# First turn, branch gates, head norm and row stage of a decoder step reordered

## The diff under test

Start: the first sample's 16 pages are loaded ahead of the modulation weights and turned first; SiLU runs ahead of the compression matrices' loads, which have semaphores of their own; the bias is summed in four column groups inside the first turn.

```diff
+                for r in range(N_PAGES // PG):
+                    pages(0, r, True)
+                ada(0, 0, True)
+                sp.dma_start(w1[:, 1, :, :], A["cmp_v_w1"][0].rearrange("s d e -> d s e")).then_inc(s_wv, 16)
+                ada(0, 1, True)
+                ada(0, 2, True)
+                for r in range(N_PAGES // PG):
+                    pages(1, r)
+                for i in range(3, 6):
+                    ada(0, i)
+                for i in range(3):
+                    ada(1, i)
...
+                        for s in range(CB):
+                            j = s % 4
+                            ins = pe.matmul(k.bank[7][32 * j:32 * j + 1, i * P:(i + 1) * P], peT[:, i, s:s + 1], w1[:, i, s, :],
+                                            start=(s < 4), stop=(s >= CB - 4))
...
+                def first_turn():
+                    pages(0, 0, N_PAGES)
+                    for i in range(2):
+                        pe.wait_ge(s_pc[i], N_PAGES // 2)
+                    pe.wait_ge(s_wk, 16)
+                    compress_hidden(k, pe, NCS, w1, past, s_pre, (0,))
+                    chunk(0, 0)
+                    turned(0, 0)
+                    pe_bias()
+                    chunk(0, 1)
+                    turned(0, 1)
+                    compress_hidden(k, pe, NCS, w1, past, s_pre, (1,))
+                    pages(1, 0, 3)
+                    chunk(0, 2)
+                    turned(0, 2)
+                    pe.wait_ge(s_pe1, 3)
+                    pe.wait_ge(s_sil, 2)
+                    compress_out(k, pe, NCS, w2, sil, s_out)
```

```diff
+                    for t in range(KT):
+                        j = t % 4
+                        ins = pe.matmul(bank[4][32 * j:32 * j + 32, 0:NT], wg[:, t, :], hT[:, t, 0:NT], start=(t < 4),
+                                        stop=(t >= KT - 4))
...
                     for i, (at, n) in enumerate(ROWS):
-                        for t in range(KT):
-                            ins = pe.matmul(bank[4 + i][0:n, 0:NG], hT[:, t, at:at + n], wg[:, t, :], start=(t == 0),
-                                            stop=(t == KT - 1))
-                        ins.then_inc(s_g, 1)
+                        ins = pe.matmul(bank[5][0:n, 32 * i:32 * i + 32], low[0][:, at:at + n], k.stack[:, :], start=True, stop=True)
```

```diff
+                for i, (a, b) in enumerate(((A["cmp_k_w1"], A["cmp_k_w2"]), (A["cmp_v_w1"], A["cmp_v_w2"]))):
+                    sp.dma_start(k.c_w2[:, i, :], b[0]).then_inc(k.s_c_w, 16)
+                    if i:
+                        sp.wait_ge(k.s_state_out, 16 * (NB + 1))
+                    sp.dma_start(k.c_w1[i], a[0].rearrange("s d e -> d s e")).then_inc(k.s_c_w, 16)
...
                 for t in range(RT):
-                    dve.wait_ge(s_m, t + 1)
-                    dve.scalar_tensor_tensor(out=k.y[:, t, :], in0=k.bank[t % 4][:, 0:NT], scalar=-1.0 / 64,
-                                             in1=k.y[:, t, :], op0=ALU.mult, op1=ALU.add).then_inc(s_c, 1)
-                    dve.wait_ge(s_c, t + 1)
-                    dve.tensor_tensor(sq[:, t, :], k.y[:, t, :], k.y[:, t, :], ALU.mult).then_inc(s_q, 1)
-                dve.wait_ge(s_r, RT)
-                step(dve.reciprocal(sd[:, :, :], sd[:, :, :]))
-                step(dve.tensor_tensor(k.y, k.y, sd[:, :, :], ALU.mult))
+                    dve.wait_ge(s_q, t + 1)
+                    dve.scalar_tensor_tensor(out=k.y[:, t, :], in0=k.bank[t % 4][:, 0:NT], scalar=k.par[:, C_LNW + t:C_LNW + t + 1],
+                                             in1=k.g[:, t, :], op0=ALU.mult, op1=ALU.mult).then_inc(s_g, 1)
+                for t in range(4):
+                    bonus_gated(t)
+                dve.wait_ge(s_r, 1)
+                dve.reciprocal(root, root).then_inc(s_i, 1)
+                for t in range(4, RT):
+                    bonus_gated(t)
+                dve.wait_ge(s_g, RT)
+                dve.wait_ge(s_a, RT)
                 for t in range(RT):
...
+                    dve.wait_ge(s_b, t + 1)
+                    dve.tensor_tensor(k.y[:, t, :], k.y[:, t, :], k.bank[5 + t % 3][:, 0:NT], ALU.mult).then_inc(s_w, 1)
+                    dve.wait_ge(s_w, t + 1)
+                    dve.tensor_tensor(k.mixT[:, RT + t, :], k.bonus[:, t, :], k.y[:, t, :], ALU.add)
```

```diff
+                pe.wait_ge(k.s_c_w, 16 * 4)
+                chunks = k.pT[:, :, :].rearrange("p a n -> p (a n)")
+                for i in range(2):
+                    for s in range(CB):
+                        j, at = s % 2, (CMP_T + 2 * i) * NT + s
+                        ins = pe.matmul(k.bank[7 - i][64 * j:64 * j + NC2, 0:P], chunks[:, at:at + CS * (NC2 - 1) + 1:CS],
+                                        w1[i][:, s, :], start=(s < 2), stop=(s >= CB - 2))
+                    ins.then_inc(s_pre, 1)
+                for m in range(6):
+                    turned(m)
+                pe.wait_ge(s_part, 2)
+                for i in range(2):
+                    ins = pe.matmul(k.bank[7][:, 64 * i:64 * i + NC2], part[:, i, :], both[:, :], start=True, stop=True)
+                ins.then_inc(s_sum, 1)
+                for m in range(6, 3 * len(ROWS)):
+                    turned(m)
```

More of the change, by code:

```diff
@@ L170, in _ @@
                 sp.wait_ge(s_tab, 16)
[L172 to L200, removed]
@@ L201, in _, with ada, pages @@
-                turn(0, True)
-                with sp.Fori(1, NB) as b:
+                def ada(b, i, fresh=False):
+                    n = b * 2 * PER + i
+                    if not fresh:
+                        sp.wait_ge(s_half, n - RING + 1)
+                    hf = i % 2
+                    col = (b * PER + i // 2) * CH
+                    sp.dma_start(w[i % RING][:, :, :], w_view[:, hf * HK:(hf + 1) * HK, bass.ds(col, CH)])\
+                        .then_inc(s_w[i % RING], 16)
+                def pages(b, r, fresh=False):
+                    if not fresh:
+                        sp.wait_ge(s_t, (b - 1) * N_PAGES + PG * (r + 1))
+                    for j in range(PG):
+                        page = sp.value_load(table[0:1, bass.ds(b * N_PAGES + r * PG + j, 1)], min_val=0,
+                                             max_val=A["cache_cmp_kv"].shape[1] - 1)
+                        sp.dma_start(raw[r][:, j, :], A["cache_cmp_kv"][0, bass.ds(page, 1)]
+                                     .rearrange("o s kv g d -> (o s) (kv g d)")).then_inc(s_raw[r], 16)
@@ new lines, in turn @@
+                def turn(b, last):
+                    ada(b, 3)
+                    ada(b, 4)
+                    if last:
+                        ada(b, 5)
+                        return
+                    pages(b + 1, 0)
+                    pages(b + 1, 1)
+                    ada(b, 5)
+                    ada(b + 1, 0)
+                    pages(b + 1, 2)
+                    pages(b + 1, 3)
+                    ada(b + 1, 1)
+                    ada(b + 1, 2)
+                with sp.Fori(1, NB - 1) as b:
@@ L203, in _ @@
                     turn(b, False)
+                turn(NB - 1, True)
                 sp.wait_ge(s_kv, 2 * NB)
@@ L276, in _, with pe_bias @@
                 ins.then_inc(s_cT, 1)
[L277 to L286, removed]
-                pe.wait_ge(s_ready, 3)
-                pe.wait_ge(s_pe1, 2)
+                pe.wait_ge(s_ready, 3)
+                def pe_bias():
+                    pe.wait_ge(s_wl, 16 * 4)
+                    pe.wait_ge(s_wk, 16)
+                    pe.wait_ge(s_wv, 16)
+                    for i in range(2):
+                        ins = pe.transpose(k.bank[6][:, i * CB:(i + 1) * CB], pe_rows[:, i, :], k.ident[0:CB, 0:CB])
+                    ins.then_inc(s_pe0, 1)
+                    pe.wait_ge(s_pe1, 1)
+                    for i in range(2):
[3 more added lines that the diff above has]
+                                            start=(s < 4), stop=(s >= CB - 4))
+                    ins.then_inc(s_pe0, 1)
+                    pe.wait_ge(s_pe1, 2)
+                    for i in range(2):
+                        ins = pe.matmul(k.bank[6][:, i:i + 1], bias_part[:, i * P:(i + 1) * P], k.ones[:, 0:1], start=True, stop=True)
+                    ins.then_inc(s_pe0, 1)
                 def chunk(b, r):
@@ L317, in pages, with turn @@
                         ins.then_inc(s_t, 1)
-                def turn(b, first, last):
+                past = lambda i, s: xt[:, 2 * i:2 * i + 2, s % CS, s // CS:s // CS + NCS]
+                def first_turn():
+                    pages(0, 0, N_PAGES)
+                    for i in range(2):
+                        pe.wait_ge(s_pc[i], N_PAGES // 2)
+                    pe.wait_ge(s_wk, 16)
+                    compress_hidden(k, pe, NCS, w1, past, s_pre, (0,))
[11 more added lines that the diff above has]
+                    compress_out(k, pe, NCS, w2, sil, s_out)
+                def turn(b, last):
                     chunk(b, 0)
@@ L328, in turn @@
```

(99 more changed lines are left out.)

175 lines of the change are left out of this document (84 added, 91 removed).

## The program it belongs to

```python
def compress_blocks(rows, w1, pe, w2):        # 32 rows x 128 -> one compressed row, stride 16
    ...
    pre = jnp.einsum('pd,pde->e', pe, w1)     # the bias
    for i in range(r):
        pre = pre + jnp.einsum('bcpgd,pde->bcge', ch[:, i:i + nc], w1[i * CMP_STRIDE:(i + 1) * CMP_STRIDE])
    return jnp.einsum('bcge,ef->bcgf', jax.nn.silu(pre), w2)
...
    mod = jax.nn.silu(c) @ lp['w_ada'] + lp['b_ada']              # start, beside the past pages' compression
    gates = jax.nn.sigmoid(proj[..., GATE_OFF:IN_WIDTH].astype(jnp.float32)).reshape(B, T, 3, G, HPG, 1)
...
    mu = jnp.mean(y, axis=-1, keepdims=True)                      # head norm, heads of 64
    var = jnp.mean(jnp.square(y - mu), axis=-1, keepdims=True)
    y = ((y - mu) * lax.rsqrt(var + GN_EPS)).reshape(B, T, RWKV_WIDTH) * lp['ln_x_w'] + lp['ln_x_b']
    ...
    return (y + bonus) * g, S_T
```

## Where the time went without the edit

| what | value |
|---|---|
| measured, median of 3 | 2762.85 us (2758.69 to 2765.48) |
| profiled execution | 2760.75 us, span 2758.9 us |
| TensorE busy | 2374.0 us (86%) |
| VectorE busy | 751.4 us (27%) |
| ScalarE busy | 315.6 us (11%) |
| mean granted clock of TensorE | 0.914 |

### Profiler output for the unedited kernel

How to read it: one execution, slowest core, us unless ns; L and a number is a source line. 1 busy time by engine, 2 the same in 40 slices (tenths; PEclk the granted TensorE clock), 3 DMA queues, 4 the chain that set the end, 5 groups by cost and what they waited for, 6 DMA issues and landing times. The chain is left out here.

```text
span 2758.9 us, 49010 instructions
## 1 busy us (share of the span) xinstructions
PE 2374.0 (86%) x21123; PEld 1733.4 (63%) x21123; DVE 751.4 (27%) x2030; ACT 315.6 (11%) x716; POOL 70.1 (3%) x119
## 2 busy tenths in 40 slices
PE   5999999499999967774876897799999999999996
PEld 4677677377777857753754576556665665666563
DVE  0211111320123044436465213411122121112215
ACT  0100110101210000010332101110001011000011
POOL 0000000000000000000112001000000000000000
PEclk9999999699999977676698898899999999999998
DMA  5888885343334430012747612899999999999991
GB/s 219 316 324 314 304 337 200 127 111 100 114 122 136 105 131 5 5 32 69 172 155 291 239 61 104 334 425 425 426 416 426 421 424 426 417 421 426 421 422 44
DMA packets 205116, 687.57 MB, mean 249 GB/s; under 512 B 38986, under 2 KB 85019, under 8 KB 165371
## 3 DMA queue, kind: packets, MB, share of 16 engines
q1 hardware_dynamic: 194706, 640.42, 59.6%
q0 software_dynamic: 7056, 38.29, 4.2%
q10 hardware_dynamic: 3220, 6.86, 0.6%
HBM read 687.09 MB, written 19.86 MB: 256 GB/s over the span
## 5 line engine op out<-in xcount | busy, mean ns | idle before, releaser
L2540 PE MATMUL bank<-sb_gate_w,sb_x_picked 128*64 128x256 f32 x2048 | 331.0, 388 | 52.5 <-DMA sb_up_w<-in_w_up_dram 52.5
L588 PE MATMUL bank<-sb_hT,sb_w_in 128*128 128x296 f32 (+1 forms) x1408 | 356.5, 413 | 14.7 <-PEq L471 14.7
L588 PEld LDWEIGHTS bank<-sb_hT,sb_w_in 128*128 128x128 f32 x1408 | 269.0, 192 | 97.3 <-issue 19.2
L2540 PE MATMUL bank<-sb_up_w,sb_x_picked 128*64 128x256 f32 x2048 | 330.0, 387 | 0.0
L2540 PEld LDWEIGHTS bank<-sb_gate_w,sb_x_picked 128*64 128x64 f32 x2048 | 175.6, 140 | 124.2 <-issue 79.8
L2565 PE MATMUL bank<-sb_down_w,sb_hiddenT 128*64 128x512 f32 x1024 | 226.8, 594 | 9.0 <-ACT sb_x_picked L2622 9.0
L397 PE MATMUL bank<-sb_cmp_xT,sb_cmp_w 128*128 128x254 f32 x1024 | 223.4, 379 | 6.7 <-ACT sb_cmp_xT L213 5.8
L397 PEld LDWEIGHTS bank<-sb_cmp_xT,sb_cmp_w 128*128 128x128 f32 x1024 | 193.2, 190 | 39.0 <-ACT sb_cmp_xT L213 8.4
L2540 PEld LDWEIGHTS bank<-sb_up_w,sb_x_picked 128*64 128x64 f32 x2048 | 179.4, 140 | 48.5
L2692 DVE TENSOR_TENSOR sb_hidden<-sb_hidden,bank 128x256 f32<-128x256 f32 x32 | 13.5, 421 | 679.9 <-ACT sb_hidden L2630 679.9
L2565 PEld LDWEIGHTS bank<-sb_down_w,sb_hiddenT 128*64 128x64 f32 x1024 | 84.2, 137 | 128.9 <-issue 115.3
(11 more groups left out here) (549 smaller groups left out, 2482.9 us busy)
## 6 DMA issues: line engine op xcount, KB each, us to landing
sb_gate_w<-in_w_gate_dram SPq DMA_DIRECT2D x64, 2048.0 KB, 16.6
sb_up_w<-in_w_up_dram SPq DMA_DIRECT2D x64, 2048.0 KB, 21.2
sb_down_w<-in_w_down_dram SPq DMA_DIRECT2D x64, 2048.0 KB, 16.6
sb_w_ada<-in_w_ada_dram SPq DMA_DIRECT2D x48, 2048.0 KB, 10.9
sb_w_in<-in_w_in_dram SPq DMA_DIRECT2D x22, 2048.0 KB, 8.2
sb_cmp_raw<-in_cache_cmp_kv_dram SPq DMA_DIRECT2D x128, 256.0 KB, 7.7
sb_sample_kv<-in_w_out_dram SPq DMA_DIRECT2D x16, 1024.0 KB, 10.8
sb_sample_kv<-in_state_win_kv_dram SPq DMA_DIRECT2D x8, 1024.0 KB, 15.1
```

The costliest lines, as they stand in the source:

```text
L588: ins = pe.matmul(bank[j % 4][:, 0:wide], ch[:, t, j % 2 * P:(j % 2 + 1) * P], hT[:, t, 0:wide], start=(t == 0), stop=(t == KT - 1))
L2540: ins = pe.matmul(bank[b][64 * half:64 * half + 64, col:col + 256], x[:, t, b * 64:b * 64 + 64], w[i][:, t % CK, half * 256:half * 256 + 256],
```

## Timing with the edit

The kernel now needs 2.7% less time.

The changed kernel takes 2689.32 us (median of 4 runs, 2675.34 to 2695.26) against 2764.16 us (median of 4, 2758.69 to 2766.17): ratio 0.9725, 95% interval 0.9685 to 0.9765. A second set of runs gave 2685.72 against 2766.41 us, ratio 0.9726 (0.9694 to 0.9758). The profiled execution of the changed kernel took 2690.35 us, span 2688.6 us.

A forecast was written before the change was run, and what follows sets the result against it. The prediction took TensorE's order of work, not the weight queues, to set the time in three places. Savings of 25 + 8 + 16 + 24 = 73 us turn 2762.85 into 2690 us, 8 in 10 between 2672 and 2715.

The forecast's parts named there:

- Start, forecast 25: Start, up to the compressed keys: new order and bias over four column groups bring first keys from 122.1 to about 95; some 25 us saved.
- let the DMA queue set the first turn: Start: at 316 GB/s the 25 MB up to the sixth modulation half land at about 85 us, first keys at about 95.
- The later turns keep their length: Start: the turns after the first stay as long as before, 52.8 us a turn.
- Gates, forecast 8: Gates: 96 short matmuls from 932.2 to 943.5 us become 32 of 288 columns, needing 3 to 4; 8 us saved.
- Head norm, forecast 16: Head norm: VectorE's reciprocal falls from 14.55 us to 1.82 on 288 columns; norm 19 instead of 35.7, 16 us saved.
- its 3 us for waiting between engines: Head norm: about 3 us of latency, counted within the new norm's 19 us.
- Row stage, forecast 24: Row stage: matrices load inside the norm and the compression gets shorter; rows take 25 instead of 49, 24 us saved.
- about 14 by two groups side by side: Row stage: compression as 128 matmuls of 128 columns, two side by side, takes about 14 us instead of 27.51.
- where the forecast had 10: Row stage: table work of 9 us and the transposes run beside and after the compression, 10 us.
- bound by its weight loads: Row stage: the old compression's 27.51 us at half clock are set by weight loads.
- The stages behind are only shifted: Stages behind the changed ones: they only move in time, so the savings sum to 73 us.
- The ways to the slower side: Strongest: first turn waits for matrices behind pages, and strided weight loads are several times slower than 190 ns; 2775 us, slower 0.02.

## Review

### Why the prediction was right

The forecast was 2690 us in a range of 2672 to 2715; measured were 2689.32 us against 2764.16 before, and 2685.72 against 2766.41 in a second set of runs.

**The main cause, shown.** Four stages got shorter, by 78.1 us in the traces: the row stage from 49.6 to 18.9 us, the start from 491.8 to 467.8, the head norm from 35.9 to 21.7, the gates with the last tiles from 41.9 to 32.7. The first three were shown by undoing a part. With the loads of the compression matrices put back into the row stage it took 36.8 us instead of 18.9; with the compression's old form and early matrices 36.1. With the whole start put back its end came at 491.4 us instead of 467.8. With the norm's old arithmetic alone the norm took 36.0 us instead of 21.5 and the kernel 20.9 us more. The gates were read from traces only: all runs that had them in the new form show them 9 us shorter.

**Start, forecast 25, measured 24.0.** The total was near, and two steps behind it were not right. The forecast let the DMA queue set the first turn: the last modulation weights land at 85 us, and two short multiplications put the first keys at about 95. The keys came at 91.9, but not by that way: those weights had landed by 75 us (the last was issued at 61.4 and took 13.4), and TensorE turned to them at 85.34 without a wait, after its other work. The queue cost the first turn one wait of 3.2 us for modulation weights, up to 64.5. That the number came near is partly luck. "The later turns keep their length" failed as well: the second turn took 58.4 us instead of 53.0. In it TensorE waited 3.4 us for modulation weights, the first of them issued only when it had freed one of the three buffers at the end of the first turn, and was busy 1.9 us longer. With the old start no such turn exists (370.5 us for the seven later turns, 375.9 with the new one). 30.2 us were gained in the first turn and 6.2 given back.

**Gates, forecast 8, measured 9.2.** 96 matmuls over 11 us became 32 within 2; the forecast had given these 3 to 4.

**Head norm, forecast 16, measured 14.2.** The step was right, fewer columns for VectorE's reciprocal: that of 2304 columns took 14.55 us, that of 288 columns on 16 partitions 1.94. The forecast's 19 us for the new norm were 21.7: its 3 us for waiting between engines were too few, as VectorE waits for centred rows, for the root and for the spread columns.

**Row stage, forecast 24, measured 30.7.** The forecast took away the wait for the matrices, and cut the compression from 27.51 us to about 14 by two groups side by side. Both steps were right, the size of the second was off. The matrices are there when the stage begins, by 1.4 us in one profile and 0.9 in the other: without the early load TensorE starts 17.9 us later, and a head norm much shorter than this one would bring the wait back. The compression takes 10.04 us. At the low clock throughout it would take 13.3, an estimate from 48 matmuls in 5.00 us at a granted clock of 0.50, and so what the forecast gave it. What the forecast did not have is that in this form the clock rises to 1.00 on the way: the first half takes 6.7 us at 0.55, the second 3.4 at 1.00. What follows the compression took 8.9 us where the forecast had 10.

The two parts do not add up: undone one at a time, the early load is worth 17.9 us and the new form 17.2, which is 35.1, and together they brought 30.7. In the kernel before, transposes of 6.50 us ran inside the wait for the matrices.

In the new form the swap of operands alone brought 27.49 us down to 15.50, and the second column group 15.50 to 10.04. The swap did this by way of the clock: at 0.50 a matmul takes 215 ns in the old form and 209 in the swapped one (11 in 2.30 us), and only at 1.00, which the old form never reached here, 108 (64 in 6.9 us). The second group halves the time at either clock.
This is the swap of stationary and streaming operand with two column tiles that the Trainium skill describes (TensorEngine Tiling (Array Packing), When to Use Tiling); the trace agrees that it pays.
The Trainium skill also says that a weight load takes time by the columns of the stationary operand, whatever its rows (TensorE: Matmul & The Clock Gate, LDWEIGHTS (loading the stationary operand)). The trace fits in direction: at the low clock a load of 128 columns takes 333 ns (median, old form) and one of 33 strided columns 177 (new form). The forecast called the old form bound by its weight loads, and the runs bear it out: with 1, 30 or 33 columns moving over a stationary operand of 128, 128 matmuls took 27.47, 27.51 and 27.49 us. But the swap shortened the loads at the price of 128 moving columns, and at the same clock that came to the same time.

**"The stages behind are only shifted" was not exact.** In the first profile they took 7.8 us back, 5.4 of them in the scan, whose code did not change. Six runs with the changed kernel's scan and buffers gave 264.1 to 272.4 us against 266.9 before; so no effect of the change is needed to explain it. The cause of that spread was not isolated; the granted clock of the scan lies between 0.69 and 0.71 in the profiles where it was read. Terms off by +6.7 in the row stage and -1.8 in the norm, and these 7.8 us, cancelled in part: the forecast of the whole is closer than its terms, and that is luck. The stages from attention to second norm spread as much, 372.7 to 381.9 us in seven profiles with the same code there.

**The ways to the slower side did not happen.** The forecast feared strided weight loads several times slower than 190 ns: they took 138 ns (median, both clocks together). It feared column groups that do not overlap: they do, 3.4 us against 6.9. And the first turn waits for pages and weights but starts on its pages at 15.5 us instead of 64.75.

### What to carry to other kernels

Price a stage in three parts: what it waits for at its head, what its operations take, and at which clock; here the early load (17.9 us) and the new form (17.2 us) were worth about the same, and together 30.7. When an earlier phase is sped up, look at the buffers and the queue that feed it: here 6.2 of the 30.2 us gained in the first turn were paid back later, most of it in the second, where TensorE waited for loads issued late. And if a stretch of many matmuls with few moving columns stands at 1.2 GHz from end to end although TensorE is busy throughout, try the operands swapped: here the clock then rose, and that rise was nearly the whole gain of the swap.

### What the runs showed of the hardware that was not expected

With the matrices as the stationary operand (128 columns) and 33 columns moving, TensorE was busy for 27.42 of 27.50 us, and the granted clock stayed at 0.50, 1.2 GHz, to the last matmul. In the same place, after the same norm, 128 matmuls with the operands swapped, in one column group, had 0.83 in their first 8.6 us and 1.00, 2.4 GHz, after; in two groups they had 0.55 in the first 6.7 us and 1.00 after. So matmuls back to back were not enough here for the clock to rise. The width of the stationary operand alone does not explain it: the transposes right behind the old form have 128 stationary columns too, with 128 moving, and they stood at 0.50 for 2.4 us and had 0.96 in the next 2.0. What decides it was not isolated further. The Trainium skill says that activity releases the throttle (TensorE: Matmul & The Clock Gate, What's actually happening); the runs with the operands swapped agree, and the old form does not, if busy is taken as the profile counts it. The measurement decides, and a busy share of 100% does not promise the high clock.

When the clock rises varies between kernels with the same code in this place: the compression in two groups took 10.04 and 9.97 us in the two profiles of the changed kernel, 9.93 with the matrices loaded late, 9.65 with the old norm and 8.80 with the old start. So a difference of 1 us in such a stretch needs more than one trace.

At the low clock a matmul took 215 ns in the old form and 209 with the operands swapped. At equal clock two column groups instead of one halved the time: 6.9 us against 3.4 for 64 instructions at 1.00, and 209 ns a matmul against 104 at 0.50.
